# One block more of the down projection as seven products, with VectorE's work on them merged

**Trace summary.** The page is one execution under the profiler, slowest core; times in us unless marked ns, Lnnn a source line. Parts: engine busy times, 40 slices in busy tenths (PEclk is TensorE's granted clock), DMA queues, the critical chain, the costliest instruction groups (busy, mean ns, idle before and its releaser), DMA issues.

```text
span 2210.4 us, 28611 instructions
## 1 busy us (share of the span) xinstructions
PE 2196.4 (99%) x11370; PEld 1882.4 (85%) x11370; DVE 1527.7 (69%) x2034; ACT 1074.7 (49%) x1405; POOL 244.1 (11%) x250
## 2 busy tenths in 40 slices
PE   9999999999999999999999999999999999999998
PEld 7888888888888888888888888888888888888886
DVE  6655666776666666887785556767866676668877
ACT  5444555444444444544454454554444444445453
POOL 1751000130000000000008410002200000000001
PEclk9999999999999999999999999999999999999999
DMA  8655565666666666666665555656666666666665
GB/s 274 200 163 161 157 214 173 184 190 189 191 190 191 191 191 211 207 193 200 208 195 169 165 162 150 222 173 190 190 189 188 188 189 191 190 213 202 197 201 178
DMA packets 210213, 420.94 MB, mean 190 GB/s; under 512 B 13056, under 2 KB 15136, under 8 KB 209056
## 3 DMA queue, kind: packets, MB, share of 16 engines
q1 hardware_dynamic: 207216, 406.37, 59.0%
q0 software_dynamic: 2432, 12.22, 1.6%
q10 hardware_dynamic: 432, 0.52, 0.1%
HBM read 416.97 MB, written 2.10 MB: 190 GB/s over the span
## 4 chain that ended last, share of the span: by engine, by line
PE 98%; DVE 1%; DMA 0%; ACT 0%; issue 0%; POOLq 0%; POOL 0%; SPq 0%; DVEq 0%
PE ps L1508 29%; PE ps L1512 15%; PE ps L1396 15%; PE ps L1394 15%; PE ps L1395 15%; PE ps L1560 1%; PE ps L1559 1%; PE ps L1558 1%; PE ps L1439 1%; PE ps L1657 1%; PE ps L1631 1%; PE ps L1608 1%; DMA raw<-in_w_in_dram 0%; PE ps L1664 0%; PE ps L1382 0%; PE ps L1677 0%
## 5 line engine op out<-in xcount | busy, mean ns | idle before, releaser
L922 DVE TENSOR_TENSOR wlo<-raw,whi 128x1024 fp32r<-128x1024 f32 x731 | 921.8, 1272 | 500.8 <-ACT whi L651 495.2
L651 ACT ACTIVATE whi<-raw 128x1024 fp32r<-128x1024 f32 x731 | 767.0, 1058 | 714.7 <-DMA raw<-in_w_up_dram 218.5
L1508 PE MATMUL ps<-xT,whi 128*128 128x512 f32 x2816 | 657.3, 390 | 0.0
L1508 PEld LDWEIGHTS ps<-xT,whi 128*128 128x128 f32 x2816 | 522.4, 188 | 104.6 <-ACT qkT L672 0.4
L1394 PE MATMUL ps<-whi,xT 128*128 128x512 f32 x920 | 368.8, 401 | 0.0
L1396 PE MATMUL ps<-whi,xT 128*128 128x512 f32 x920 | 359.1, 390 | 0.0
L1395 PE MATMUL ps<-wlo,xT 128*128 128x512 f32 x920 | 358.2, 389 | 0.0
L1512 PEld LDWEIGHTS ps<-xT,wlo 128*128 128x128 f32 x2816 | 350.5, 192 | 7.5
L1512 PE MATMUL ps<-xT,wlo 128*128 128x256 f32 x2816 | 352.8, 283 | 0.0
L1394 PE MATMUL ps<-whi,hT 128*128 128x512 f32 x552 | 214.7, 389 | 0.0
L1395 PE MATMUL ps<-wlo,hT 128*128 128x512 f32 x552 | 214.7, 389 | 0.0
(11 more groups left out here) (237 smaller groups left out, 1586.5 us busy)
## 6 DMA issues: line engine op xcount, KB each, us to landing
raw<-in_w_gate_dram SPq DMA_DIRECT2D x176, 512.0 KB, 4.0
raw<-in_w_up_dram SPq DMA_DIRECT2D x176, 512.0 KB, 4.0
raw<-in_w_in_dram SPq DMA_DIRECT2D x175, 512.0 KB, 3.7
raw<-in_w_down_dram SPq DMA_DIRECT2D x140, 512.0 KB, 3.7
raw<-in_w_out_dram SPq DMA_DIRECT2D x64, 512.0 KB, 3.8
sraw<-in_w_down_dram SPq DMA_DIRECT2D x36, 512.0 KB, 5.6
xres<-in_x_dram POOLq DMA_DIRECT2D x4, 512.0 KB, 6.0
lnb<-in_ln_g_dram POOLq DMA_DIRECT2D x2, 1024.0 KB, 7.6
```

The source lines that it names most:

```text
L651: act.activation(whi[:, s, :, :], raw[:, s, :, :], ACT.Copy).then_inc(hi_done, 1)
L922: dve.tensor_tensor(wlo[:, s, :, :], raw[:, s, :, :], whi[:, s, :, :].bitcast(F32), ALU.subtract)\
L1508: return pe.matmul(ps[:, bank, :], whi[:, s, kk, m * P:(m + 1) * P], xT[:, kt, :, :].rearrange("p a s -> p (a s)"), start=kt == 0, stop=kt ...
```

**Timings so far.**

- time, median of 3 runs: 2212.76 us (2212.05 to 2212.78)
- profiled execution's own time: 2212.4 us
- its span: 2210.4 us
- granted TensorE clock, mean: 0.999
- PE busy: 2196.4 us (99%)
- DVE busy: 1527.7 us (69%)
- ACT busy: 1074.7 us (49%)
- DMA, mean over the span: 190 GB/s
- chain that ended last: PE 98%, DVE 1%

**Computes.**

```python
def conv_ffn(x, w_gate, w_up, conv_w, conv_b, w_down):
    S = x.shape[1]
    g = x @ w_gate
    u = x @ w_up
    gp = jnp.pad(g, ((0, 0), (CONV_WIDTH - 1, 0), (0, 0)))
    gc = conv_b
    for j in range(CONV_WIDTH):
        gc = gc + conv_w[j] * gp[:, j:j + S]
    return (jax.nn.silu(gc) * u) @ w_down
...
    for l in range(DEPTH):
        y = mixer_sublayer(x, w_in[l], lbs[l], a_norm_w[l], c_sinks[l], w_out[l], cos, sin)
        x = layer_norm(ALPHA * x + y, ln1_g[l], ln1_b[l])
        y = conv_ffn(x, w_gate[l], w_up[l], conv_w[l], conv_b[l], w_down[l])
        x = layer_norm(ALPHA * x + y, ln2_g[l], ln2_b[l])
```

**Modification.** In the second half of each layer's down projection a fifth block becomes a set of seven products, so the sets stand after groups 41, 45, 49, 53 and 57 of 68 (before 42, 46, 50 and 54 of 70). The number of groups of a layer is no longer a multiple of the ring's six, so buffer and fill are counted across layers. The weight sums T1 and T3 are one operation over two strided pairs; high and low parts are made in three runs of two, three and two factors instead of one by one; the first set's sums move from group 9 to group 6. The additions to the residual read a product bank once for two targets. The chunk's own evacuation (`y_chunk`) now stands ahead of the additions in the order of the step. ScalarE's six copies of gain and bias start at group 64, two per group (before at 62, one per group).

```diff
-SETS_AT = ((9, 14, 19, 24, 29), (42, 46, 50, 54))
+SETS_AT = ((9, 14, 19, 24, 29), (41, 45, 49, 53, 57))
...
-SET_STEP = [a - 1 for a in SET_AFTER]
+FORM_STEP = [a - 1 for a in SET_AFTER]
+SUM_STEP = [6] + SET_AFTER[1:]
...
-SUM_ORDER = ("T1", "T3", "T2", "T4")
+SLOT = {"T1": 0, "B11": 1, "B12": 2, "T3": 2, "B21": 3, "B22": 4, "T2": 5, "T4": 6}
+RUNS = ((3, 5), (0, 3), (5, 7))
+RUN_OF = [next(r for r, (lo, hi) in enumerate(RUNS) if lo <= SLOT[name] < hi) for name in FACTORS]
...
-SLOT = {"B11": 0, "B12": 1, "T3": 1, "B21": 2, "B22": 3, "T1": 4, "T2": 5, "T4": 6}
-SUMS = (((4,), (4, 6, 5)), ((4, 6, 7), (4, 6, 7, 5)))
...
+def ring_slot(layer, n):
+    return (layer * GROUPS + n) % RING
...
-GB_AT = 62
+GB_AT, GB_STEP = 64, 2
...
-            def set_high(layer, k, part):
-
-                for i in ((0, 1), (2, 3, 4), (5, 6))[part]:
-                    name = FACTORS[i]
...
-                    act.activation(shi[:, SLOT[name], :], sraw[:, SLOT[name], :], ACT.Copy).then_inc(set_hi, 1)
+            def set_high(layer, k, run):
+
+                count = set_count(layer, k)
+                if run == 0:
+                    act.wait_ge(set_in[1], 16 * count)
+                elif run == 1:
+                    act.wait_ge(set_in[0], 16 * count)
+                    act.wait_ge(set_sums, 3 * count - 2)
+                else:
+                    act.wait_ge(set_sums, 3 * count)
+                slots = slice(*RUNS[run])
+                act.activation(shi[:, slots, :], sraw[:, slots, :], ACT.Copy).then_inc(set_hi, 1)
...
-                    if layer == DEPTH - 1 and 0 <= n - GB_AT < 2 * POOL_PIECE:
-                        gain_or_bias(layer, n - GB_AT)
+                    if layer == DEPTH - 1 and 0 <= n - GB_AT < 2 * POOL_PIECE // GB_STEP:
+                        for k in range(GB_STEP):
+                            gain_or_bias(layer, GB_STEP * (n - GB_AT) + k)
...
-            def add_products(layer, c, t):
-
-                cols = slice(c * CW, (c + 1) * CW)
-                if c % 2 == 0:
-                    wait_read(dve, layer, in_banks(c)[t], ("down", c))
-                for i, bank in enumerate(SUMS[t][c % 2]):
-                    if i == 0 and c % 2 == 1:
-                        link(dve.scalar_tensor_tensor(xres[:, t, cols], xres[:, t, cols], ALPHA, ps[:, bank, :],
-                                                      ALU.mult, ALU.add))
-                    else:
-                        link(dve.tensor_tensor(xres[:, t, cols], xres[:, t, cols], ps[:, bank, :], ALU.add))
+            def add_products(layer, half, part):
+
+                a, both = slice(2 * half * CW, (2 * half + 1) * CW), slice(2 * half * CW, (2 * half + 2) * CW)
+                b = slice((2 * half + 1) * CW, (2 * half + 2) * CW)
+                tokens = lambda bank: ps[:, bank, :].unsqueeze(1).broadcast_to([P, TT, CW])
+                second = xres[:, 1, both].rearrange("p (c s) -> p c s", c=2)
+                if part == 0:
+                    for t in range(TT):
+                        wait_read(dve, layer, in_banks(2 * half)[t], ("down", 2 * half))
+                    dve.scalar_tensor_tensor(xres[:, :, b], xres[:, :, b], ALPHA, tokens(4), ALU.mult, ALU.add)
+                    link(dve.tensor_tensor(xres[:, :, a], xres[:, :, a], tokens(4), ALU.add))
+                if part == 1:
+                    link(dve.tensor_tensor(second, second, tokens(6), ALU.add))
+                    link(dve.tensor_tensor(second, second, tokens(7), ALU.add))
+                if part == 2:
+                    link(dve.tensor_tensor(xres[:, 0, b], xres[:, 0, b], ps[:, 6, :], ALU.add))
+                    link(dve.tensor_tensor(xres[:, :, b], xres[:, :, b], tokens(5), ALU.add))
...
-                    dve.tensor_tensor(slot("T1"), slot("B12"), slot("B11"), ALU.subtract).then_inc(set_sums, 1)
-                    dve.wait_ge(set_sums, done + 1)
-                    dve.tensor_tensor(slot("T3"), slot("B22"), slot("B12"), ALU.subtract).then_inc(set_sums, 1)
+                    dve.tensor_tensor(sraw[:, 0:3:2, :], sraw[:, 2:5:2, :], sraw[:, 1:3, :], ALU.subtract)\
+                        .then_inc(set_sums, 1)
...
-            def set_low(layer, k, part):
-
-                for i in ((0, 1), (2, 3, 4, 5, 6))[part]:
-                    name = FACTORS[i]
-                    if i == 0:
-                        dve.wait_ge(set_sums, 4 * set_count(layer, k))
-                    dve.wait_ge(set_hi, PER_SET * (set_count(layer, k) - 1) + i + 1)
-                    dve.tensor_tensor(slo[:, SLOT[name], :], sraw[:, SLOT[name], :],
-                                      shi[:, SLOT[name], :].bitcast(F32), ALU.subtract).then_inc(set_lo, 1)
+            def set_low(layer, k):
+
+                count = set_count(layer, k)
+                dve.wait_ge(set_sums, 3 * count)
+                for run in range(len(RUNS)):
+                    slots = slice(*RUNS[run])
+                    dve.wait_ge(set_hi, len(RUNS) * (count - 1) + run + 1)
+                    dve.tensor_tensor(slo[:, slots, :], sraw[:, slots, :], shi[:, slots, :].bitcast(F32),
+                                      ALU.subtract).then_inc(set_lo, 1)
...
                 for half in range(2):
-                    summed, c = SETS_AT[half][-1] + 3, 2 * half
+                    summed = SETS_AT[half][-1] + 3
+                    if n == summed:
+                        y_chunk(layer, 1, 2 * half, in_banks(2 * half))
                     if n == summed + 1:
-                        for t in range(TT):
-                            add_products(layer, c, t)
+                        add_products(layer, half, 0)
                     if n == summed + 2:
-                        chunk_stats(c)
-                        add_products(layer, c + 1, 0)
+                        add_products(layer, half, 1)
+                        chunk_stats(2 * half)
                     if n == summed + 3:
-                        add_products(layer, c + 1, 1)
+                        add_products(layer, half, 2)
                         free_products()
...
-                    pe.wait_ge(set_lo, PER_SET * (set_count(layer, k) - 1) + i + 1)
+                    pe.wait_ge(set_lo, len(RUNS) * (set_count(layer, k) - 1) + RUN_OF[i] + 1)
```

More of the change, by code:

```diff
@@ L67, in down_group, with ring_fill @@
     return c, n - first, n - first + len(SETS_AT[c // 2])
-LAYER_FILLS = GROUPS // RING
+def ring_slot(layer, n):
+    return (layer * GROUPS + n) % RING
+def ring_fill(layer, n):
+    return (layer * GROUPS + n) // RING + 1
 LAG = 3
@@ L256, in program @@
         mix = sb("mix", [P, KT, SEQ])
-        forms = nc.alloc_sbuf_tensor_at("forms", [P, 3 * PREPARED + 1, 2, P], F32R, offset=mix_at)
+        forms = nc.alloc_sbuf_tensor_at("forms", [P, KT, 2, P], F32R, offset=mix_at)
         flat = mix[:, :, :].rearrange("p k s -> p (k s)")
@@ L282, in program @@
         hT = nc.alloc_sbuf_tensor_at("hT", [P, FT, 2, SEQ], F32R, offset=arena_base)
+        forms_end = nc.alloc_sbuf_tensor_at("forms_end", [P, 3, 2, P], F32R, offset=arena_base + FT * 2 * SEQ * 4)
         lnb1 = nc.alloc_sbuf_tensor_at("lnb1", [P, 2, D_MODEL], F32,
@@ L410, in third_form, with three_forms @@
                 return hT[:, GK * pair, :, P:SEQ]
-            return forms[:, 3 * PREPARED + pair - len(SETS_AT[1]), :, :]
+            return forms[:, KT - 1, :, :]
+        def three_forms(pair):
+            if 3 * pair + 3 <= KT:
+                return forms[:, 3 * pair:3 * pair + 3, :, :]
+            return forms_end[:, :, :, :]
         def operand(pair, name):
@@ L417, in operand @@
             if name in ("S1", "S2", "S4"):
-                return forms[:, 3 * pair + ("S1", "S2", "S4").index(name), :, :]
+                return three_forms(pair)[:, ("S1", "S2", "S4").index(name), :, :]
             t, kk = int(name[1]) - 1, int(name[2]) - 1
@@ L430, in load @@
             def load(w, layer, moving, n, row, col):
-                s = (moving + n) % RING
+                s = ring_slot(layer, moving + n)
                 wait_groups(sp, layer, moving + n + 1 - RING)
@@ L479, in _ @@
                             row = (GK * pair + kk) * P
-                            sp.dma_start(sraw[:, 2 * kk:2 * kk + 2, :].rearrange("p s n -> p (s n)"),
+                            sp.dma_start(sraw[:, 2 * kk + 1:2 * kk + 3, :].rearrange("p s n -> p (s n)"),
                                          w_down[layer, row:row + P, half * 2 * CW:(half + 1) * 2 * CW])\
@@ L645, in split_hi @@
             def split_hi(layer, moving, n):
-                s = (moving + n) % RING
-                act.wait_ge(raw_in[s], layer * (LAYER_FILLS * 16) + ((moving + n) // RING + 1) * 16)
+                s = ring_slot(layer, moving + n)
+                act.wait_ge(raw_in[s], 16 * ring_fill(layer, moving + n))
                 wait_groups(act, layer, moving + (n + 1 - RING))
@@ L723, in hidden_hi @@
                     .then_inc(h_hi, 1)
-            def set_high(layer, k, part):
```

(69 more changed lines are left out.)

**Forecast.** The prediction took TensorE as the bound where the change acts. Its terms, -1.4 us for fewer matmuls and +2.0 us for waiting at the last layer's end, summed to +0.6 us: 2213.4 us, within 2211.0 to 2215.4.

**Effect.** New time over old: 1.0017, so close to no change.

The changed kernel takes 2216.04 us (median of 21 runs, 2215.0 to 2217.15), the kernel before in the same comparison 2212.26 us (21 runs, 2211.54 to 2212.95). The ratio is 1.0017, with a 95% interval of 1.0011 to 1.0023: 3.8 us slower, by the median inside the 0.2% band (the interval reaches past it), and outside the predicted range.

What follows compares the result with a forecast made beforehand.

Steps and rivals of the forecast that it cites:

- the last set of each second half: Down projection: last set now after group 57 of 68, not 54 of 70, leaving five plain groups before the skewed end, not ten.
- TensorE isn't waiting for: After the last set: merged sums, low parts and additions shorten VectorE, which TensorE isn't waiting for; by themselves they bring nothing.
- the gain: Down projections: a block as a set takes 21 matmuls, not 24; six fewer in all at 0.227 us, 1.36 us saved.
- the copies: End of last layer: two ScalarE copies of 0.58 us before each of the last three weight splits; TensorE waits about 2 us.
- Layer 0, which has no copies: End of layer 0's down projection: without the copies, VectorE just gets through.
- The strongest way to a slower time: After each layer's last set: two-target additions take double, 2.3 us; VectorE falls about 5.8 us behind; time about 2222 us.
- The prediction's terms for VectorE's work before it frees the product banks: After the last set: three weight splits, five merged 1024-wide operations (about 1.15 us each), five 512-wide (0.71 us), about 13.1 us.
- TensorE's few waits in the kernel before: Whole execution: TensorE waits for another engine only a few microseconds, at the norms, not in the down projections.

**Why the prediction was wrong.**

**The main cause.** The changed kernel is 3.8 us slower mainly because VectorE's sums and low parts for the first set of seven products stand three weight groups earlier, at group 6 of each down projection instead of 9. This costs 3.6 us; ScalarE's copies at the end of the last layer cost about another 1.6, and the six matmuls saved give back 1.3. VectorE works its queue in order, and in the changed kernel it is less than 3 us ahead of TensorE there: it ended the low part of group 7 at 884.8 us, and TensorE came to that group at about 887.7. Some 6.6 us of the set's work now stood ahead of the low part of group 8 (two of its operations, 1.3 us of it, ahead of group 7 already), which TensorE needs first, while the set itself isn't used before group 9 is done. That is about 1.8 us of TensorE's time per layer. With this work alone put back to group 9 the kernel took 2212.45 us instead of 2216.04; with it alone moved early in the kernel before, 2216.4 instead of 2212.21.

The Trainium skill, in "PSUM — Partial Sum Buffer", section "Engine vs sequencer instructions", says that VectorE's and ScalarE's queues are strictly first in, first out. The trace of the changed kernel agrees: the high part of group 8 was there at about 888.8 us, and its low part began only when the set's last one had run, at 890.71.

**The step that failed.** The prediction asked what the change moves and answered only for the last set of each second half. The diff's other move, the first set's work from group 9 to 6, has no term in its sum at all, and no reason is given for leaving it at nothing. All that it says of VectorE's changed work is that "TensorE isn't waiting for" VectorE there, so that doing less of it brings nothing; that doing the same work earlier can cost something isn't asked. That no wait was in the profile said that VectorE had been ahead, not by how much: at group 8 of layer 0 it was 5.4 us ahead, and the same low part began 7.1 us later (890.71 instead of 883.64 us). The set's 6.6 us are nearly all of that; the low part of group 6 had also begun 0.7 us later, and 0.2 us of waiting fell away. With this term, by 3.6 us, the forecast of 2213.4 would have been 2217.0, within a microsecond of the 2216.04 measured.

**Why the same work costs nothing at the other sets.** There VectorE is further ahead. In the changed kernel the low part right behind a later set's work is still ready 5.5 to 8.4 us before TensorE uses it, and ahead of 16 of these 18 sets VectorE sits waiting for the set's weights to land. One reason shows in the kernel before: TensorE spends 21 matmuls, 4.8 us, on a set and takes no group from the ring in that time, and VectorE's lead grows from 5.3 us at group 9, ahead of the first set, to 9.7 us at group 10, behind it. The first set has none before it, and the loads of the first groups of the projection come late: in the changed kernel VectorE sat 1.33 us before the low part of group 6 until its high part was there, and ScalarE 2.94 us before that for the load. No run here separates the two reasons.

**What was right: the gain.** Six matmuls less at a pace of 0.227 us were forecast as 1.36 us. With the first set's work put back and the copies moved to the end the kernel took 2210.88 us, 1.33 less than the kernel before, and its down projections took 232.59 and 232.62 us instead of 233.27.

**What was nearly right: the copies.** ScalarE's two copies ahead of each of the last three weight splits were forecast to cost 2.0 us in the last layer. With the copies alone put behind the last split the kernel took 1.9 us less (2214.12); with the first set's work put back already, moving the copies took off another 1.57 (2212.45 to 2210.88), and the gaps in the changed kernel's trace come to 1.6. The path is the one forecast: ScalarE's first copy began 13.2 us after the end of the last set (2176.29 to 2189.49 us; 13.1 was forecast), and then a group took 2.0 us (2.2 was forecast). Layer 0, which has no copies, gets through without a gap, as was said, but with 0.3 us to spare: the low part of the second of the last five groups ended at 1090.52 us and TensorE began with it at 1090.79. It is the order on ScalarE that costs, not the copies' length: put behind the last split, all six take 3.2 us in one piece and end at 2195.25 us, and the norm first uses their banks at 2198.80.

**What did not happen.** The strongest way to a slower time that the prediction named was that additions which read one PSUM bank for two targets take double, 2.3 us. They take 1.21 to 1.22 us for 1024 columns, the time of a weight split.

**The merging by itself.** It shortened VectorE by little: seven low parts of a set went from 4.30 to 4.03 us. (That VectorE is busy 11 us less in all isn't the merging alone: there are two sets more and four weight splits fewer in it.) In the kernel before TensorE was waiting for none of this work, and the six matmuls account for the whole 1.33 us gained, so there is no sign that the merging gave a part of it. With the early place of the first set's work, the merged kernel lost about 1.8 us per layer and the unmerged one 2.0.

**Two slips that did not matter.** The prediction's terms for VectorE's work before it frees the product banks (eight operations of 1.15 us and five of 0.71) add up to 12.75 us, not to the 13.1 it goes on with; measured were 13.2. And it put all of TensorE's few waits in the kernel before at the norms; that holds for 2.1 of the 5.1 us, and the other 3.0 lie in the kernel's first 30 us. None lies in a down projection, which is what the argument needed.

**What to carry to other kernels.**

An engine that nobody is seen waiting for has slack, and slack is a number at each point: before moving work ahead of something on an in-order engine, read from the two timelines how long before its use that something is ready, there and not on the average, and compare it with the work put in front. Go through a diff for every constant that moves work, the one that looks like a tidy-up too; here the first element of one list (group 6 instead of 9, 3.6 us) cost more than twice what the six matmuls saved (1.33 us). Where an engine's small copies aren't needed until later, put them behind the last thing that the bound engine waits for.

**What the runs showed of the hardware that was not expected.**

A wait costs TensorE more than its idle time: at the gap ahead of weight group 8 in layer 0 of the changed kernel the profile puts 1.44 us down to VectorE, but the two starts lie 1.83 us apart, 1.60 over the pace of 0.227, and the next one another 0.1 late; the first matmul after it lasts 0.50 us instead of 0.39. The 0.16 us between 1.44 and 1.60 are the part of a matmul's 0.39 us that the next one otherwise overlaps. At the end of layer 1 the first of the three gaps (0.50 us between starts) has no idle time in that list at all. So gaps are read from the starts.

Merging saves less than the durations of the merged operations say. The low parts of a set last 679 to 694 ns for 512 columns and 1215 to 1226 for 1024, so that two of 512 seem to cost about 0.15 us more than one of 1024. But in a run of independent ones the next starts before the last has ended: from start to start they are 0.60 and 1.14 us apart, and two of 512 cost 0.06 us more. Seven take 4.30 us, not 7 x 0.685 = 4.8, and the merged three 4.03.

The Trainium skill, in "VectorE: DVE Perf Modes", section "⚠️ The TRN2 errata — SBUF-src ops pay a fixed extra latency per instruction", gives a float32 addition of two tensors (N + 151) / 0.96 ns, and 691 ns for 512 columns; estimates from it are 1224 ns for 1024 and 1757 for 1536. The traces agree for one operation (medians of these low parts, which are float32 subtractions: 684, 1222 and 1751 ns).
